# One decoder layer on eight cores: gate products and state pass in bf16 parts, other step orders and banks, w_ada in columns

## What was changed

The gate product z, in the state pass and in the mixers, has bf16 operands in high and low parts, stacked along the contraction (w_lr4, lra4, lraP, w_sm4). The low-rank projection of the mixers is made in kv, as 16 more columns, and transposed. The log gate is kept as zh and zl, two bf16 tiles, for the running sum D and its column sums. The scores' row maxima go to PSUM. The orders of a step and the banks are others. The first 2048 columns of w_ada are loaded as fp32 by SP, in eight parts, and used as fp32; all products with w_ada give columns. The bias rows, their stores and the reload of mod3 are gone. The orders of the turn and of the state pass change little and are left out here.

```diff
-PE_STEP = [("lra", "s", 0), ("sc", "t", 0), ("kqT", "t", 0), ("wo", "w", 0), ("A", "t", 0), ("kv", "s", 0), ("wo", "w", 1), ("sc", "t", 1), ("v", "s", 0),
-           ("z", "s", 0), ("U", "t", 0), ("v", "s", 1), ("sc", "t", 2), ("qb", "s", 0), ("qb", "s", 1), ("pt", "t", 0), ("o", "t", 0), ("sc", "t", 3),
-           ("D", "s", 0), ("q", "s", 0), ("r", "s", 0), ("k", "s", 0), ("pt", "t", 1), ("pv", "t", 0), ("r", "s", 1), ("pv", "t", 1), ("swaT", "s", 0),
-           ("ga", "s", 0), ("xT", "n", 0), ("gb", "s", 0), ("ga", "s", 1), ("y", "t", 0), ("gb", "s", 1)]
-ACT_STEP = [("lra", "s", 0), ("kqT", "t", 0), ("kv", "s", 0), ("sc", "t", 0), ("v", "s", 0), ("z", "s", 0), ("v", "s", 1), ("qb", "s", 0), ("sc", "t", 1),
-            ("sc", "t", 2), ("ln1", "w", 0), ("qb", "s", 1), ("o", "t", 0), ("D", "s", 0), ("sc", "t", 3), ("r", "s", 0), ("ln", "n", 0), ("r", "s", 1),
-            ("swaT", "s", 0), ("ga", "s", 0), ("gb", "s", 0), ("xT", "n", 0), ("y", "t", 0), ("ga", "s", 1), ("gb", "s", 1)]
-DVE_STEP = [("ga", "t", 1), ("sc", "t", 0), ("wo", "w", 0), ("A", "t", 0), ("kv", "s", 0), ("wo", "w", 1), ("sc", "t", 1), ("U", "t", 0), ("ln1", "w", 0),
-            ("sc", "t", 2), ("z", "s", 0), ("ln", "n", 0), ("pt", "t", 0), ("qb", "s", 0), ("qb", "s", 1), ("sc", "t", 3), ("D", "s", 0), ("o", "t", 0),
-            ("q", "s", 0), ("k", "s", 0), ("pt", "t", 1), ("pv", "t", 0), ("pv", "t", 1), ("xT", "n", 0)]
-POOL_STEP = [("kv", "s", 0), ("ga", "t", 1), ("ln1", "w", 0), ("ln", "n", 0), ("qb", "s", 1), ("D", "s", 0), ("y", "t", 0)]
+PE_STEP = [("gb", "t", 1), ("kv", "s", 0), ("sc", "t", 0), ("kqT", "t", 0), ("lra", "s", 0), ("wo", "w", 0), ("A", "t", 0), ("wo", "w", 1),
+           ("sc", "t", 1), ("U", "t", 0), ("z", "s", 0), ("v", "s", 0), ("v", "s", 1), ("sc", "t", 2), ("qb", "s", 0), ("pt", "t", 0),
+           ("qb", "s", 1), ("sc", "t", 3), ("o", "t", 0), ("D", "s", 0), ("q", "s", 0), ("r", "s", 0), ("k", "s", 0), ("pv", "t", 0), ("pt", "t", 1),
+           ("r", "s", 1), ("pv", "t", 1), ("swaT", "s", 0), ("ga", "s", 0), ("gb", "s", 0), ("xT", "n", 0), ("ga", "s", 1), ("y", "t", 0)]
+ACT_STEP = [("kv", "s", 0), ("lra", "s", 0), ("kqT", "t", 0), ("sc", "t", 0), ("z", "s", 0), ("v", "s", 0), ("sc", "t", 1), ("v", "s", 1),
+            ("zh", "s", 0), ("qb", "s", 0), ("sc", "t", 2), ("ln1", "w", 0), ("qb", "s", 1), ("o", "t", 0), ("D", "s", 0), ("sc", "t", 3),
+            ("r", "s", 0), ("r", "s", 1), ("swaT", "s", 0), ("ln", "n", 0), ("ga", "s", 0), ("gb", "s", 0), ("xT", "n", 0), ("ga", "s", 1),
+            ("y", "t", 0), ("gb", "s", 1)]
+DVE_STEP = [("ga", "t", 1), ("kv", "s", 0), ("sc", "t", 0), ("A", "t", 0), ("wo", "w", 0), ("wo", "w", 1), ("sc", "t", 1), ("U", "t", 0),
+            ("z", "s", 0), ("ln1", "w", 0), ("sc", "t", 2), ("ln", "n", 0), ("qb", "s", 0), ("pt", "t", 0), ("sc", "t", 3), ("qb", "s", 1),
+            ("D", "s", 0), ("q", "s", 0), ("o", "t", 0), ("k", "s", 0), ("pt", "t", 1), ("pv", "t", 0), ("pv", "t", 1), ("xT", "n", 0)]
+POOL_STEP = [("kv", "s", 0), ("ga", "t", 1), ("zl", "s", 0), ("ln1", "w", 0), ("ln", "n", 0), ("qb", "s", 1), ("D", "s", 0), ("y", "t", 0)]
+BANK = {"kv": 7, "lra": 0, "z": 0, "Lc": 0, "pt0": 0, "pt1": 5, "kT": 0, "kqT": 6, "A": 7, "U": 4, "o": 6, "sc0": 4, "sc1": 6, "sc2": 4,
+        "sc3": 4, "pv0": 0, "pv1": 5, "pv2": 7, "qT": 6, "y": 7, "xT": 6}
...
+            def load_part(i):
+                s = d_part[PARTS[i]]
+                sy.dma_start(out=ada_part[i][:, :, :], in_=w_ada_d.rearrange("(k p) c -> p k c", p=128)[:, :, i * 256:(i + 1) * 256]).then_inc(
+                    s.sem, s.landed(i))
...
             const(d_ccol, c_col[:, :], c_col_d[:, :])
-            const(d_bcol, bcol[:, :, :], b_col_d.rearrange("p (a k) -> p a k", a=2))
-            const(d_cb, cbt[:, :], cb_d[:, :])
+            for i in range(4):
+                load_part(i)
             for m in range(-NPRE, 4 - NPRE):
                 load_x(m)
+            for i in range(4, 8):
+                load_part(i)
...
-            def row(i):
-                bk = take("a", ("row", i), v_row, i)
+            def ada(i):
+                bk = take("a", ("ada", i), v_one, "ada", i)
                 te.wait_ge(d_w[slab_key[i]].sem, d_w[slab_key[i]].of("ada", i))
-                for kc in range(KC):
-                    m = te.matmul(bk[0:1, :], lhsT=sc_bf[:, kc:kc + 1], rhs=w512[slab_key[i]][:, kc, :], start=(kc == 0), stop=(kc == KC - 1))
-                done(m, p_pre, "row", i)
+                for j in range(4):
+                    for kc in range(KC):
+                        m = te.matmul(bk[:, j:j + 1], lhsT=w512[slab_key[i]][:, kc, j * 128:(j + 1) * 128], rhs=sc_bf[:, kc:kc + 1],
...
-                bk = take("a", ("plra", g), a_lraP, g)
+                bk = take("a", ("plra", g), v_lo, "p", g)
                 if g == 0:
-                    te.wait_ge(d_wsm.sem, d_wsm.of())
+                    te.wait_ge(g_init.sem, g_init.of("sm4"))
                 te.wait_ge(a_hTp.sem, a_hTp.of(g, 2))
                 te.wait_ge(v_hTp.sem, v_hTp.of(g, 3))
                 for kc in range(KC):
-                    m = te.matmul(bk[0:16, 0:W], lhsT=w_sm[:, kc, 0:16], rhs=hTp[:, kc, 0:W], start=(kc == 0), stop=(kc == KC - 1))
+                    m = te.matmul(bk[:, 0:W], lhsT=w_sm4[:, kc, :, :].rearrange("p g c -> p (g c)"), rhs=hTp[:, kc, 0:W], start=(kc == 0), stop=(kc == KC - 1))
                 done(m, p_pre, "lra", g)
...
+                if s == 0:
+                    te.wait_ge(v_c.sem, v_c.of("w_lr4"))
+                done(te.matmul(bk[:, :], lhsT=lraT[:, :], rhs=w_lr4[:, :], start=True, stop=True), p_mix, "z", s)
...
+                te.wait_ge(a_silc.sem, a_silc.of())
+                for i in range(8):
+                    if i in (0, 4, 6, 7):
+                        te.wait_ge(d_part[PARTS[i]].sem, d_part[PARTS[i]].of({0: 3, 4: 5}.get(i, i)))
+                    for j in range(2):
                         for kc in range(KC):
-                            m = te.matmul(bk[:, 4 * i + j:4 * i + j + 1], lhsT=w512[slab_key[i]][:, kc, j * 128:(j + 1) * 128], rhs=sc_bf[:, kc:kc + 1],
+                            m = te.matmul(bk[:, 2 * i + j:2 * i + j + 1], lhsT=ada_part[i][:, kc, j * 128:(j + 1) * 128], rhs=c_col[:, kc:kc + 1],
                                           start=(kc == 0), stop=(kc == KC - 1))
                 done(m, p_pre, "mod")
...
             def lra(s, a):
-                bk = take(0, ("lra", s), a_lra, s)
+                bkb = take(BANK["lra"], ("lra", s), a_lra, s)[:, :].bitcast(BF16)
+                te.wait_ge(v_lo.sem, v_lo.of(s))
+                done(te.transpose(bkb[:, 0:128], lra4[:, :, :].rearrange("p g c -> p (g c)"), ident_bf[:, :]), p_mix, "lra", s)
+            def kv(s, a):
                 te.wait_ge(a_hT.sem, a_hT.of(s))
                 te.wait_ge(v_hT.sem, v_hT.of(s))
-                for kc in range(KC):
-                    m = te.matmul(bk[0:16, 0:128], lhsT=w_sm[:, kc, 0:16], rhs=hTs[s % 2][:, kc, :], start=(kc == 0), stop=(kc == KC - 1))
-                done(m, p_mix, "lra", s)
-            def kv(s, a):
-                proj(("kv", s), s, w_sm[:, :, 16:272], v_ropek, s, ring=0)
+                proj(("kv", s), s, w_sm[:, :, :], v_ropek, s, ring=BANK["kv"])
             def z(s, a):
-                bk = take(0, ("z", s), v_ls, s)
+                bk = take(BANK["z"], ("z", s), v_ls, s)
                 te.wait_ge(a_lra.sem, a_lra.of(s))
-                done(te.matmul(bk[:, :], lhsT=lraT[:, :], rhs=w_lr[:, :], start=True, stop=True), p_mix, "z", s)
+                if s == 0:
+                    te.wait_ge(v_c.sem, v_c.of("w_lr4"))
+                done(te.matmul(bk[:, :], lhsT=lraT[:, :], rhs=w_lr4[:, :], start=True, stop=True), p_mix, "z", s)
...
             def D_(s, a):
                 bk = take("proj", ("D", s), a_E, s)
-                te.wait_ge(v_ls.sem, v_ls.of(s))
-                done(te.matmul(bk[:, :], lhsT=tri, rhs=zt[:, :], start=True, stop=True), p_mix, "D", s, 0)
-                bk = take(0, ("Lc", s), v_ein, s)
+                te.wait_ge(a_zh.sem, a_zh.of(s))
+                te.matmul(bk[:, :], lhsT=tri[:, :], rhs=zh[:, :], start=True, stop=False)
+                te.wait_ge(g_zl.sem, g_zl.of(s))
+                done(te.matmul(bk[:, :], lhsT=tri[:, :], rhs=zl[:, :], start=False, stop=True), p_mix, "D", s, 0)
+                bk = take(BANK["Lc"], ("Lc", s), v_ein, s)
                 for h in range(4):
-                    m = te.matmul(bk[:, 2 * h:2 * h + 2], lhsT=zt[:, h * 128:(h + 1) * 128], rhs=selc, start=True, stop=True)
+                    te.matmul(bk[:, 2 * h:2 * h + 2], lhsT=zh[:, h * 128:(h + 1) * 128], rhs=selc[:, :], start=True, stop=False)
+                    m = te.matmul(bk[:, 2 * h:2 * h + 2], lhsT=zl[:, h * 128:(h + 1) * 128], rhs=selc[:, :], start=False, stop=True)
                 done(m, p_mix, "D", s, 1)
...
-                bks = [take((6 if u == 1 else 4) + g, ("sc", t, u, g), a_P, t, u) for g in range(2)]
```

(118 more changed lines are left out.)

252 lines of the change are left out of this document (128 added, 124 removed).

## The program it belongs to

```python
# D_MODEL 1024, BATCH 4, SEQ 8192, GLA_RANK 16, GLA_TAU 16, D_FF 2816
mod = c_act @ w_ada[l] + b_ada[l]                 # c_act = silu(c); 6 * 1024 values a sequence
shift1, scale1, gate1, shift2, scale2, gate2 = [m[:, None, :] for m in jnp.split(mod, N_MOD, axis=-1)]
h = layer_norm(x) * (1.0 + scale1) + shift1
qa, ka, va, ra, lra, qb, kb, vb, gates = jnp.split(h @ w_in[l], SPLIT_POINTS, axis=-1)
log_a = jax.nn.log_sigmoid((lra @ gla_w_lr[l] + gla_b_lr[l]).astype(jnp.float32)) / GLA_TAU
o_a = gla_chunked(qa, ka, va, log_a)              # sums log_a along a chunk, then exp
y_a = (rms_norm(o_a, gla_norm_g[l]) * jax.nn.silu(ra...)).reshape(B, S, D)
y_b = swa_with_sinks(partial_rope(qb...), partial_rope(kb...), vb, swa_sinks[l]).reshape(B, S, D)
y = jax.nn.sigmoid(g_a) * y_a + jax.nn.sigmoid(g_b) * y_b
x = layer_norm_affine(ALPHA * x + gate1 * (y @ w_o[l]), ln1_g[l], ln1_b[l])
h2 = layer_norm(x) * (1.0 + scale2) + shift2
# then u = conv3(h2 @ w_up), x = layer_norm_affine(ALPHA * x + gate2 * ((gelu(u_gate) * u_val) @ w_down), ...)
```

## Baseline

| | before |
|---|---|
| median of 3 runs (lowest to highest) | 2559.9 us (2544.12 to 2794.17) |
| span of the profiled execution, slowest core | 2547.8 us (cores 2536.7 to 2547.8) |
| busy PE, DVE, ACT, POOL | 2376.6, 1909.0, 1534.2, 1124.0 us |
| mean granted TensorE clock, slowest core | 0.981 |
| PE busy, clock and DMA share, 0 to 100 us | 46.39 us, 0.85, 0.99 |
| PE busy, clock and DMA share, 100 to 300 us | 171.76 us, 0.95, 0.75 |
| PE, DVE, ACT busy, 1000 to 1300 us | 289.41, 225.74, 204.01 us |
| chain that ended last, by engine | PE 66%, DVE 16%, issue 8%, ACT 5%, DMA 3% |

### One profiled run, no edit

One profiled execution on the slowest core, in us unless ns is written; L12 is line 12 of the kernel. 1 busy time (PEld: TensorE's weight loads), 2 busy tenths in 40 slices (PEclk: granted clock), 3 DMA queues, 4 the chain that ended last, 5 costly groups with the idle time before them and its releaser, 6 DMA issues.

```text
span 2547.8 us, 50953 instructions; the slowest of 8 cores (2536.7 to 2547.8 us)
## 1 busy us (share of the span) xinstructions
PE 2376.6 (93%) x14486; PEld 1168.5 (46%) x14486; DVE 1909.0 (75%) x3850; ACT 1534.2 (60%) x3287; POOL 1124.0 (44%) x1538
## 2 busy tenths in 40 slices
PE   2888889999999999999999998899999999999998
PEld 1333444444544544544454454444444444444443
DVE  3576767777777777777777777778787878788786
ACT  1666556666666666666666666455464646455562
POOL 2222053443443444444344343455555554655554
PEclk9799999999999999999999998999999999999999
DMA  9997132534521221210000006431112120211111
GB/s 166 183 186 145 42 92 41 80 54 66 80 43 34 51 51 26 51 43 26 26 34 34 18 34 195 140 107 59 59 44 73 34 75 31 78 34 67 45 40 50
DMA packets 75826, 174.38 MB, mean 68 GB/s; under 512 B 7497, under 2 KB 44873, under 8 KB 74866
## 3 DMA queue, kind: packets, MB, share of 16 engines
q1 hardware_dynamic: 48562, 128.10, 15.4%
q0 software_dynamic: 26992, 43.03, 13.4%
HBM read 180.03 MB, written 51.40 MB: 91 GB/s over the span
## 4 chain that ended last, share of the span: by engine, by line
PE 66%; DVE 16%; issue 8%; ACT 5%; DMA 3%; DVEq 1%; POOL 1%; another core or an unknown queue 0%; ACTq 0%; POOLq 0%; SPq 0%
PE bank L1016 22%; PE bank L822 14%; PE bank L1028 11%; PE bank L976 4%; DVE stats L1453 3%; DVE negm L1600 2%; DVE mrow L1594 2%; DVE bank L1589 2%; DMA w_ga<-w_ada 2%; DVE PTp L1682 1%; PE bank L843 1%; ACT P L1049 1%; ACT hp L1049 1%; DVE U L1624 1%; PE bank L745 1%
## 5 line engine op out<-in xcount | busy, mean ns | idle before, releaser
L1016 PE MATMUL bank<-h2T,w_up 128*128 128x512 bf16 x2816 | 612.6, 380 | 3.8 <-DVE acc L1792 2.0
L1016 PEld LDWEIGHTS bank<-h2T,w_up 128*128 128x128 bf16 x2816 | 275.0, 98 | 337.9 <-issue 9.2
L1028 PE MATMUL bank<-w_down_sb,fbuf 128*128 128x512 bf16 x1408 | 307.6, 379 | 0.1
L1049 ACT ACTIVATE acc<-bank,cb,cw 128x512 f32<-128x512 f32 x352 | 273.1, 779 | 41.5 <-POOL fbuf L2034 40.1
L1792 DVE SCALAR_TENSOR_TENSOR acc<-bank,cw,acc 128x510 f32<-128x510 f32 x352 | 263.5, 749 | 37.4 <-DVE acc L1789 0.9
L1789 DVE SCALAR_TENSOR_TENSOR acc<-bank,cw,acc 128x511 f32<-128x511 f32 x352 | 261.2, 742 | 29.4 <-ACT acc L1049 22.6
L2034 POOL TENSOR_TENSOR fbuf<-acc,acc 128x512 bf16<-128x512 f32 x176 | 224.1, 1273 | 24.4 <-ACT acc L1049 20.6
L1028 PEld LDWEIGHTS bank<-w_down_sb,fbuf 128*128 128x128 bf16 x1408 | 136.9, 98 | 161.5 <-issue 0.6
L1892 POOL TENSOR_TENSOR rn<-mv,small 128x1 f32<-128x1 f32 x162 | 36.9, 228 | 370.4 <-DVE mv L1460 369.9
L1049 ACT ACTIVATE halo<-bank 128x2 f32<-128x2 f32 x352 | 60.1, 171 | 198.9 <-PE bank L1016 197.6
L2045 POOL TENSOR_TENSOR acc<-acc,edge 128x2 f32<-128x2 f32 x352 | 69.9, 199 | 242.0 <-DVE acc L1792 214.7
(11 more groups left out here) (254 smaller groups left out, 5029.9 us busy)
## 6 DMA issues: line engine op xcount, KB each, us to landing
xr<-x_main SPq DMA_DIRECT2D x33, 512.0 KB, 4.7
s_x<-xr SPq DMA_DIRECT2D x33, 512.0 KB, 4.6
xa<-s_x SPq DMA_DIRECT2D x33, 512.0 KB, 3.9
xb<-s_x SPq DMA_DIRECT2D x32, 512.0 KB, 3.6
xr<-x_pre SPq DMA_DIRECT2D x31, 512.0 KB, 8.4
out<-xb SPq DMA_DIRECT2D x30, 512.0 KB, 2.7
s_up<-w_up POOLq DMA_DIRECT2D x8, 1408.0 KB, 18.7
w_up<-s_up SPq DMA_DIRECT2D x11, 1024.0 KB, 13.7
```

What stands on the lines that cost most here:

```text
L1016: m = te.matmul(bk[:, :], lhsT=w_up[c // 4][:, kc, (c % 4) * 128:(c % 4 + 1) * 128], rhs=h2T[:, kc, :], start=(kc == 0), stop=(kc == KC - 1))
L1028: m = te.matmul(bk[:, :], lhsT=fbuf[:, kk, s * 128:(s + 1) * 128], rhs=w_down[:, kk, half * 512:(half + 1) * 512], start=(kk == 0), stop=( ...
L1049: ac.activation(out=out, in_=in_, func=func, **kw).then_inc(s.sem, s.up(*event))
```

## Forecast, written ahead of the run

The prediction took TensorE to set the pace in the mixers. From the lowest run, 2544 us, it took 65 us (60 in the mixers, 5 ahead of them) and came to 2479 us, range 2430 to 2550.

## Timing with the edit

Change in run time: +3.0%.

The kernel became slower: 2625.77 us median of 4 runs (lowest 2623.46), against 2552.71 us of before, ratio 1.0299 with a 95% interval of 1.0266 to 1.0332. The forecast was 2479 us. The kernel before has a fourth run here, 2545.52 us.

What follows compares the result with a forecast made beforehand.

Steps and rivals of the forecast that it cites:

- 5 us before them: Ahead of the mixers: fp32 gate products and bias-row stores and reloads go, against added subtractions and fp32 passes; 5 us gained.
- its work falls by 2.2 us a step: Mixers: cheaper z, D, column sums and low-rank part cut TensorE's step by 2.2 us, 72 us over 33 steps.
- The low-rank part: Mixers: the separate projection of 0.55 to 0.61 us becomes one transpose and 16 more kv columns, 0.1 us.
- I count 60 us: Mixers: of 72 us saved over 33 steps, part goes back into waits, leaving 60 us gained.
- the longer gate chain: Mixers: z passes kv, copy, subtraction, transpose and another copy, D two conversions; might return time as waits or set the pace.
- VectorE's chain from the scores to P: Mixers: the new orders might make this chain the pace, in the case of 2 us of new waits a step.
- The slower case of the prediction: Mixers: 2 us of new waits a step beyond the saving give 2610 us; slower by over 2% had chance 0.06.
- the only wait of weight, for P: Mixers, 600 us of steady state: TensorE's only sizeable wait is for P, 12.8 us over 16 steps.
- 256 fp32 passes at 0.10 us each, 27 us: Ahead of the mixers: the first 2048 columns of w_ada cost TensorE 27 us, priced at 0.83/8 a pass.
- Most fit under the loads: Ahead of the mixers: most fp32 passes hide under loads, where TensorE waits 29.9 us for w_gb alone; the last do not.
- The fp32 gate products of the state pass: Ahead of the mixers: their removal saves about 0.8 us in each of some 30 products, only part on the path.
- The FFN as it is: FFN, behind the mixers: it stays as it is.

## Review

### Why the prediction was wrong

The forecast was 2479 us, from 60 us gained in the mixers and 5 us before them; measured were 2625.77 us and a ratio of 1.0299 (1.0266 to 1.0332). The main cause has two parts. The state pass, ahead of the mixers, ended 48 us later: the products of shift1 and scale1 with w_ada end at 98.9 us instead of 44.9, and only 6 of these 54 us came back behind them. And the mixers, which without the stall gain 60 us, lost 25: an addition of 16 elements a partition on VectorE takes 2.22 us, as long as GpSimd's product at the same time lasts, and TensorE waits behind it.

- **That TensorE sets the pace in the mixers, and that its work falls by 2.2 us a step: right.** The gate product takes 0.22 us instead of 1.05, the running sum 0.43 instead of 0.96, its column sums 0.21 instead of 0.83 (0.4 was forecast). The low-rank part takes some 0.4 us, where 0.1 was forecast: 0.15 more in kv and 0.23 for the transpose. With the slow addition moved to GpSimd alone, a step took 35.70 us instead of the 37.58 of before. With that, the constants loaded first and 75 extra matmuls at the start, the mixers up to the last tile took 1177.6 us instead of 1238.2: 60.6 us, the forecast figure.
- **"I count 60 us", with waits foreseen only in the longer gate chain and in VectorE's chain from the scores to P: wrong, and this is the larger failure.** The gate chain (low part, transpose) costs TensorE 6.7 us in 600. The price was elsewhere. In the kernel before, one small VectorE operation in each step (negm, 1.78 us instead of 0.16) already stood still until GpSimd's product with ln_bc had ended, but VectorE had freed the banks of qb before it. In the changed kernel the row maxima are in PSUM and negm takes 0.16 us at all times. The next operation, the sum of negm and the sinks, both in SBUF, takes 2.22 us, and the rotation that frees a bank now comes after it. TensorE waited 33.3 us in 600 for that bank. Behind this wait the granted clock fell to 0.50 in 10 of 28 steps, which then took 39.6 us instead of 38.1. With the addition on GpSimd the ratio fell from 1.0299 to 0.9969; with it left and only the rotation put ahead of it again, to 1.0100. The 1.78 us operation stood in the chain of waits of the kernel before; that was the place to ask what it waited for and what the new order would put behind it. The slower case of the prediction, 2 us of new waits a step beyond what is saved and 2610 us, comes near the measured time, but by luck: a step became 0.9 us longer (38.50 instead of 37.58), by another wait, and the rest was lost at the start.
- **"the only wait of weight, for P", 12.8 us in 600: read too narrowly.** The same view of before has a second, which is 0.3 us after:

```profile
PE bank L957 <- DVE tb L1702: 7.8, 16, 0.5
```

- **Why the small operation stands still.** The Trainium skill's page "SBUF — State Buffer", section "SBUF: two separate sides", says that VectorE and GpSimd share one pair of SBUF ports as an exclusive lock, which also catches a VectorE operation with two SBUF inputs against a GpSimd operation that reads SBUF. The traces agree in both kernels: 1.78 us and 2.22 us, each over within 0.03 us of the end of GpSimd's operation, while negm with one input in PSUM takes 0.16 us, and the addition takes 0.18 us where it starts before GpSimd's product.
- **256 fp32 passes at 0.10 us each, 27 us: mis-sized by two.** They took 54.75 us, 0.214 each. The price came from the mixers, where the granted clock is at 1.00, its upper level of 2.4 GHz. At the start it is at the lower, 1.2 GHz: the 32 transposes behind the passes take 3.57 us, 0.11 each, as the cold start of the kernel before has them, against 1.50 us for 24 later on. With 170 wide matmuls put in front, the passes that still found the clock at 1.00 took 0.11 us each on one core and those behind its fall to 0.50 took 0.213; all 256 still took 54.36 us on core 0. So the price was right for the level it came from, and the level was wrong.
- **The weight loads.** A fp32 weight load of 128 columns takes 186 to 192 ns in the trace of before and a bf16 one 98. The Trainium skill, "TensorE: Matmul & The Clock Gate", section "Weight-path perf modes — Fast Weight Load (FWL) and DoubleRow", says that the fast weight load is not used for FP32 inputs; the trace agrees.
- **"Most fit under the loads": wrong.** None did. TensorE waits for the identity and masks before its first product, and their load now stands behind 8 MB of w_ada and four tiles: 44.3 us. With that load put first the passes began at 24.2 us, the state pass ended 18 us earlier, and the ratio was 1.0199. The diff shows the load of the constants (d_cb) taken away from ahead of the tiles.
- **A cost the prediction left out:** the next slabs of w_ada wait until the fp32 parts have been used, as they share their SBUF. TensorE waited 22.6 us for them. With 32 passes in place of 256 (seven eighths of these sums left out) the ratio was 1.0138.
- **The fp32 gate products of the state pass: right in sign, small.** From the end of the first products to the end of the state pass it took 265.9 us before and 260.0 after, the slab waits included.
- **The FFN as it is: right** for its own length, from the first up product to the end (957.8 and 959.9 us). Some 6.5 us more went in the turn ahead of it; their cause stays open.

### What to carry to other kernels

When the engine that sets the pace gets lighter, read what the engines that free its buffers do just ahead of freeing them, above all small operations with a duration many times their usual one: a stall that cost little in one order can stand before the release of a bank in another. Look at every operation whose duration ends with another engine's operation. Count the clock too: here, in 10 of 28 steps, a wait of 2.5 us cost some 1.5 us more in the matmuls behind it. And take the price of a matmul from a place with the same clock and the same form, and ask for each load that is moved what the first instruction of each engine waits for.

### What the runs showed of the hardware

- A fp32 pass of one column with its own weight load took 0.11 us at a granted clock of 1.00 and 0.213 us at 0.50, on the same core. While such passes ran the clock did not rise: 0.50 from its fall to the last pass, 52 to 55 us, though the profile has TensorE busy all the time (25.00 of 25 us). Matmuls of 512 columns ahead of them had it at 1.00, and it fell 2 to 4 us after the last of these, on one core while TensorE was still idle.
- In the mixers a wait of TensorE of 2.1 to 2.5 us was followed within 1.3 us by a fall of the granted clock to 0.50 in 10 of 26 steps; with waits of at most 1.7 us instead, in none of 28.
- A VectorE addition of 128x16 took 2.22 us beside a GpSimd product of 128x1024 and 0.18 us where it started first; on GpSimd itself it took 0.22 us.
- In the kernel after, the views show a granted clock of 1.00 for the first 100 us of core 0, though the passes there take the same 0.214 us as in the run that shows 0.50. The trace's record of the clock has its first entry at 106.9 us there; ahead of the first entry durations tell the level.
